# Two expert layers: the first down products ahead of the next token transposes, the first tokens ahead of the order of experts, a fifth place for weights

### What does this kernel compute?

```python
def hierarchical_moe(t, ...):          # first block; the second block's _hier_moe is alike
    ...                                # top group, then the top two experts in it, weights
    # per block of tokens of one expert e:
    #   h = silu(x @ w_gate[e]) * (x @ w_up[e]);  y = h @ w_down[e]
    ...

def reference(x, ...):
    x = first_block(x, ...)            # attention mixers, hierarchical_moe (32 experts, ff 256), norm
    return second_block(x, ...)        # token mixer, layer norm, _hier_moe (32 experts, ff 512), layer norm
```

### What was edited?

- `route_dve` is split. The row numbers of the first pairs move ahead of the order of experts, and the order becomes `order_dve`, which runs after `tokens_dve` has copied the first pair's tokens.
- In the first pair alone (`y_free` false) TensorE transposes the next pair's tokens after the down products, and VectorE copies them after its part of the results.
- SyncE reads the number of each reload just ahead of it, and waits for the order of experts only where a listed number is read; the reloads that begin with fixed places no longer wait for it.
- The first layer gets a fifth place for weights (the upper half of `yg` and half of `hT`), loaded with expert 4 behind expert 3. One of the arrays that picked rows moves from `yg` to `xgT` to clear it.
- The list is read back only after the order of experts is done, because both use the memory of `cmb`.

```diff
-                m.place.append(places(m.yg[:, NT, 0:D // 2] if layer == 1 else m.sg))
+                m.place.append(places(m.xgT[:, 1, 0:4, :].rearrange("p k t -> p (k t)") if layer == 1 else m.sg))
...
-                slots = ((in_stream(16384), in_stream(0), in_stream(6144), (stream[:, 12288:16384], flat(m.rows))) if layer == 1 else
+                slots = ((in_stream(16384), in_stream(0), in_stream(6144), (stream[:, 12288:16384], flat(m.rows)),
+                          (flat(m.yg[:, NT:, :]), flat(hT)[:, 0:n])) if layer == 1 else
...
             dve.tensor_copy(m.dest_i, m.dest.rearrange("p a b -> p (a b)")).then_inc(routed, 1)
+            for q in (1, 2):
+                dve.wait_ge(*after(numbered, m.past * 3 + q))
+                step(dve.tensor_scalar(m.first_f[:, q - 1:q], bank[6 - q][:, 0:1], float(SEQ), None, ALU.add))
+            dve.tensor_copy(m.first_i, m.first_f).then_inc(first_in[0], 1)
+
+        def order_dve(dve, m):
...
             dve.tensor_copy(m.blk_i, m.blk).then_inc(routed, 1)
-            for q in (1, 2):
-                dve.wait_ge(*after(numbered, m.past * 3 + q))
-                step(dve.tensor_scalar(m.first_f[:, q - 1:q], bank[6 - q][:, 0:1], float(SEQ), None, ALU.add))
-            dve.tensor_copy(m.first_i, m.first_f).then_inc(first_in[0], 1)
...
         def list_act(act, m):
             act.wait_ge(listed, 32 * NT * (m.past + 1))
+            act.wait_ge(routed, 2 * m.past + 2)
...
             def reload(moves):
-                moves = [(n, e(), slot) for n, e, slot in moves]
+                known = []
                 for n, e, slot in moves:
+                    known.append(e())
                     sp.wait_ge(m.gu_done, n)
-                    load_gate_up(sp, m, e, slot)
-                for n, e, slot in moves:
+                    load_gate_up(sp, m, known[-1], slot)
+                for (n, _, slot), e in zip(moves, known):
                     sp.wait_ge(m.d_done, n)
                     load_down(sp, m, e, slot)
 
             def listed_expert(n):
+                sp.wait_ge(routed, 2 * m.past + 2)
...
+            turns(body)
             need = blocks_needed(sp, m)
-            turns(body)
...
             def pair(i, b, slots, y_free, tokens):          # experts_pe
-                tokens()
+                if y_free:
+                    tokens()
                 turn_hidden_pe(pe, m, i)
...
                 if not y_free:
+                    tokens()
                     pe.wait_ge(*after(first_in, m.past * 3 + 2))
...
             def pair(i, y_free, tokens):                    # experts_dve
-                tokens()
+                if y_free:
+                    tokens()
...
                 if not y_free:
+                    tokens()
                     lists_dve(dve, m)
...
             tokens_dve(dve, m, 0, 0, 6)
+            order_dve(dve, m)
             scale_rows()
...
             for e in (2, 3):
                 load_expert(sp, moe1, e, e)
+            load_gate_up(sp, moe1, 4, 4)
+            sp.wait_ge(lg_done, 1)
+            load_down(sp, moe1, 4, 4)
```

More of the change, by code:

```diff
@@ L1112, in __init__ @@
                 m.y_out = [sem(f"y_out{i}") for i in range(2)] if layer == 1 else [y_out20, y_out21]
-                m.gu_in = ((gains_in, 112), (bias_in, 32), (w_pair_in[0], 24 * PAIRS), (w_pair_in[1], 24 * PAIRS)) if layer == 1 else [
+                m.gu_in = ((gains_in, 112), (bias_in, 32), (w_pair_in[0], 24 * PAIRS), (w_pair_in[1], 24 * PAIRS), (ident_in, 16)) if layer == 1 else [
                     (hg_in[c], 16 * G_HEADS) for c in range(3)]
-                m.down_in = [(x_in[i], 16) for i in range(NT)] if layer == 1 else [
+                m.down_in = [*((x_in[i], 16) for i in range(NT)), (gain_in, 16)] if layer == 1 else [
                     (hg_in[3], 16 * G_HEADS), (hg_in[4], 16 * G_HEADS), (ret_in[0], 16 * R_HEADS)]
@@ L1125, in spare_slots @@
                 if m.layer == 1:
-                    return (2 * b, q + 1), (2 * b + 1, q + 1)
+                    return tuple((2 - 2 * b + s, q - EXPERTS // 4 + 7 + b) for s in range(2))
                 return (0, i - PAIRS_MAIN + 12), (1, i - PAIRS_MAIN + 12)
@@ L1244, in route_dve, with step @@
             dve.tensor_copy(m.dest_i, m.dest.rearrange("p a b -> p (a b)")).then_inc(routed, 1)
+            for q in (1, 2):
[3 more added lines that the diff above has]
+        def order_dve(dve, m):
+            def step(ins):
+                ins.then_inc(*dve_own.up())
+                dve.wait_ge(*dve_own.now())
             step(dve.tensor_tensor(m.cmb, m.ove.unsqueeze(1).to_broadcast([P, SPARE, EXPERTS]),
@@ L1370, in further @@
                 next_spare((i - PAIRS_MAIN + ahead) * 2, [(i * 2 + s + 1, slot) for s, (slot, _) in enumerate(m.spare_slots(i, q, b))])
+            turns(body)
             need = blocks_needed(sp, m)
-            turns(body)
             for j in range(ahead):
-                next_spare(2 * j, [(2 * (PAIRS_MAIN - ahead + j) + s + 1, slot) for s, (slot, _) in enumerate(m.spare_slots(PAIRS_MAIN + j, EXPERTS // 4, j))])
+                next_spare(2 * j, [(LAST_BLOCK[max(p for p in range(EXPERTS) if p % m.n_slots == slot)] + 1, slot)
+                                   for slot, _ in m.spare_slots(PAIRS_MAIN + j, EXPERTS // 4, j)])
             spare(sp, need, further)
```

### What did one profiled run look like?

How to read it: one execution, slowest core, us unless ns; L and a number is a source line. 1 busy time by engine, 2 the same in 40 slices (tenths; PEclk the granted TensorE clock), 3 DMA queues, 4 the chain that set the end, 5 groups by cost and what they waited for, 6 DMA issues and landing times. The chain is left out here.

```text
span 2232.5 us, 22764 instructions
## 1 busy us (share of the span) xinstructions
PE 1989.7 (89%) x8560; PEld 1088.9 (49%) x8560; DVE 813.2 (36%) x1573; ACT 400.4 (18%) x691; POOL 137.9 (6%) x139
## 2 busy tenths in 40 slices
PE   7999998898877999999999999999988888788782
PEld 4553335554434666666568776666453233233230
DVE  3426524422114455555545454323243111111115
ACT  2335531010013232222211101111110000000000
POOL 0001010221110000000000000000002111011000
PEclk9999998899997999999999999999979999999896
DMA  8412103599967111111022223222349999999992
GB/s 231 154 34 88 47 10 147 210 419 417 417 272 228 57 56 56 47 56 34 19 65 77 72 65 122 75 75 75 132 196 357 425 427 424 425 426 425 426 381 116
DMA packets 169278, 434.73 MB, mean 195 GB/s; under 512 B 25741, under 2 KB 129933, under 8 KB 143852
## 3 DMA queue, kind: packets, MB, share of 16 engines
q1 hardware_dynamic: 158212, 417.52, 48.9%
q0 software_dynamic: 10864, 16.08, 2.1%
q10 hardware_dynamic: 120, 0.03, 0.0%
HBM read 428.44 MB, written 24.74 MB: 203 GB/s over the span
## 5 line engine op out<-in xcount | busy, mean ns | idle before, releaser
L1454 PE MATMUL bank<-stream,work 128*64 128x256 f32 (+1 forms) x960 | 328.6, 501 | 60.4 <-DMA stream<-in_w 32.1
L1455 PE MATMUL bank<-stream,work 128*64 128x256 f32 (+1 forms) x960 | 328.6, 501 | 0.0
L1615 PE MATMUL bank<-hT,stream 128*128 128x512 f32 x512 | 232.8, 598 | 0.7 <-ACT hT L1006 0.7
L1454 PEld LDWEIGHTS bank<-stream,work 128*64 128x64 f32 x960 | 136.8, 145 | 158.8 <-issue 75.1
L1558 DVE TENSOR_TENSOR work<-bank,work 64x512 f32<-64x512 f32 (+1 forms) x70 | 39.1, 559 | 425.0 <-ACT work L1513 425.0
L1455 PEld LDWEIGHTS bank<-stream,work 128*64 128x64 f32 x960 | 136.8, 145 | 85.1 <-issue 70.2
L1467 PE MATMUL bank<-stream,work 128*64 128x512 f32 x624 | 141.3, 597 | 32.0 <-DVE work L1561 31.9
L1615 PEld LDWEIGHTS bank<-hT,stream 128*128 128x128 f32 x512 | 94.3, 192 | 100.6 <-issue 99.5
L1513 ACT ACTIVATE work<-bank 64x512 f32<-64x512 f32 (+1 forms) x70 | 34.2, 489 | 488.0 <-PE bank L1455 488.0
L1937 PE MATMUL bank<-stream 128*128 128x256 f32 x480 | 113.0, 383 | 3.3 <-ACT work L1964 3.3
L2221 PE MATMUL bank<-work,stream 128*128 128x512 f32 x256 | 112.5, 592 | 0.0
(11 more groups left out here) (407 smaller groups left out, 2780.8 us busy)
## 6 DMA issues: line engine op xcount, KB each, us to landing
stream<-in_w SPq DMA_DIRECT2D x72, 2048.0 KB, 25.3
work<-in_w SPq DMA_DIRECT2D x20, 2048.0 KB, 26.7
stream<-in_w_in SPq DMA_DIRECT2D x68, 512.0 KB, 4.2
stream<-in_w_gate SPq DMA_DIRECT2D x32, 1024.0 KB, 19.6
stream<-in_w_up SPq DMA_DIRECT2D x32, 1024.0 KB, 24.8
stream<-in_w_down SPq DMA_DIRECT2D x24, 1024.0 KB, 23.6
hT<-in_w SPq DMA_DIRECT2D x10, 2048.0 KB, 29.9
stream<-in_w_in SPq DMA_DIRECT2D x16, 1024.0 KB, 5.3
```

The lines of the kernel that those rows point to most:

```text
L1454: pe.matmul(bank[2 + s][other:other + 64, 0:m.ff], tokens, m.wg[slot][:, k, :], start=k == 0, stop=k == KD - 1)
L1455: last = pe.matmul(bank[2 + s][mine:mine + 64, 0:m.ff], tokens, m.wu[slot][:, k, :], start=k == 0, stop=k == KD - 1)
L1615: last = pe.matmul(bank[4 + c % 2][:, :], w_hg[:, c, k, :], hT[:, k, :], start=k == 0, stop=k == KD - 1)
```

### How long did it take before?

| what | value |
|---|---|
| time, median of 3 runs | 2236.0 us (2230.77 to 2237.62) |
| the profiled execution: time, span | 2234.35 us, 2232.5 us |
| TensorE busy, share of the span | 1989.7 us, 89% |
| mean DMA rate over the span | 195 GB/s |
| slices with DMA at 9 tenths or more: first layer's experts | slices 9 to 11, 415 to 417 GB/s and more |
| the same for the second layer's experts | slices 32 to 39, up to 427 GB/s |
| one weight load, first layer / second layer | 1024 KB / 2048 KB |

### What happened to the run time?

The edit hardly moved the run time (-0.22%).

The change takes 2230.8 us (median of 20 runs) against 2236.24 us for the kernel before on the same chip: ratio 0.9978, 95% interval 0.9971 to 0.9985, about 5 us. The profiled execution after has a span of 2228.0 us, 4.5 us under the one before.

A forecast was written before the change was run, and what follows sets the result against it. Both expert layers were taken as bound by the stream of weights. From 2236.0 us, 12 us off the first layer and 6 us off the second gave 2218 us, range 2211 to 2228.

The forecast's parts named there:

- The fifth place, 7.6 us of stream: First layer's weight stream: a fifth place lets 3 x 1024 KB pass in the idle stretch, 7.6 us less at 412 GB/s.
- First products 5.3 us earlier, reload about 6 us forward: First layer: with the order of experts behind the tokens, first products begin 5.3 us earlier, bringing SyncE's first reload forward about 6 us.
- The stream of the first layer so ends 13.6 us earlier: First layer: early reload (about 6 us) and fifth place (7.6 us) together end the weight stream 13.6 us earlier; TensorE can follow.
- A gap of 1 to 2 us in the first pair: First layer's first pair: VectorE waits for the token list before copying the next tokens, which may open 1 to 2 us.
- The second layer's 6 us, passed on to the end: Second layer: the same move makes the reload 5.3 to 7 us earlier, adding no place; the stream passes 6 us on.
- The transposes behind the down products: First pair: putting the next tokens' transposes behind the down products takes only about 1 us from its way.
- The way to the slower side: Both layers: scatters, list and gathers land behind queued weights, second pair some 18 us late each, 2254 us; slower given 0.04.

### Why was the prediction wrong by 13 us?

**What it said.** The kernel was to take 2218 us: 12 us less from the first layer, by an earlier reload of weights and a fifth place for them, and 6 us less from the second, by the earlier reload alone. Measured were 2230.8 us against 2236.24 us, ratio 0.9978 (0.9971 to 0.9985).

**The main cause.** All that the change gains is the fifth place; the earlier first products gain nothing. With the fifth place alone taken out of the change, the kernel took 2237.97 us, ratio to before 1.0007 (0.9998 to 1.0016). They gain nothing because what follows them did not come earlier. In the first layer that is two things: the token list, and the signal that the second block's products are done (the reload that waits for it came 36.8 us after the routing's start before, 35.9 us after, though the first product came 5.6 us earlier). ScalarE reads that list back ahead of the first SiLU, and the read-back waits for GpSimd's scatters. Before, the read-back was released at 417.93 us, when the first products were nearly through. After, the products' records end at 412.8 us and the read-back is released at 420.58 us: TensorE stood 11.0 us in the first layer and 7.4 us in the second. With the SiLUs put ahead of the list's read-back 6.2 us of the 11.0 us remained, until the second block's signal, and 1.4 us of the 7.4 us. In the waits of TensorE over the first layer, the waits for copied tokens (the order of experts among them) fell by 4.0 us and those for weights by 6.2 us, and the wait for hidden rows rose by 11.1 us. In the second they fell by 4.0 and 4.2 us and rose by 7.0 us.

**Step by step.**

- *The fifth place, 7.6 us of stream:* held in the changed kernel: 7.2 us by the medians with and without it, 6.5 us by the ratios. With the SiLUs ahead of the list's read-back it was worth 4.4 us (2233.3 us with four places, 2228.93 us with five; the noise of such a difference is about 2 us). The kernel before with a fifth place and nothing else was not run. The idle stretch from 390 to 400 us carries 311 GB/s instead of 51.
- *First products 5.3 us earlier, reload about 6 us forward:* true for these two, and a little more. From the routing's start the first product went from 28.2 to 22.6 us and the first reload from 33.4 to 26.4 us; the granted clock was 1.00 from 400 to 410 us, as the prediction supposed. (The 7.3 us that the prediction reads between the cast of the destinations and the first products runs from the cast's end in the first layer and from its start in the second; from its end it is 7.1 us there, which changes nothing.)
- *"The stream of the first layer so ends 13.6 us earlier":* this is the step that failed. Only the first reload came forward. The second waits for the second block's products and was issued at 418.99 us (before, 420.82 us), and the third waits for the second pair, and was issued at 437.69 us (before, 431.16 us). The third hangs on the list, by way of the second pair; what held the second is open (below). From 420 to 440 us the stream moved 250 GB/s instead of 412 to 417, a loss of 3.3 MB against the 2.2 MB that the early reload had gained. With the fifth place, the first 100 us from the routing's start moved 314 GB/s instead of 302: 1.2 MB more, which is 2.9 us at 412 GB/s where 13.6 us were forecast.
- *A gap of 1 to 2 us in the first pair:* the mechanism was found, at the wrong engine and too small. It was placed at VectorE's copy of the list. ScalarE's wait came ahead of it, and the second pair began 7.5 us later in the first layer and 4.2 us later in the second, counted from the routing's start.
- *The second layer's 6 us, passed on to the end:* failed. In the first 100 us from its routing's start the stream moved 398 GB/s instead of 388, which is 1.0 MB, or 2.4 us at 425 GB/s, and the layer took 534.7 us instead of 534.5. In these profiles a lead of 3.0 us was still there at a late issue of weights (483.5 us after the routing's start instead of 486.5), and it was gone at the last one (504.5 and 504.3 us); between them TensorE's granted clock was 0.50 from 2138 to 2144 us, where before it was so from 2146 to 2149 us only. It is one profile a kernel, so that this is where the lead goes is not shown. The pause at the first pair does not account for it: with the SiLUs ahead of the list's read-back the second pair came 49.1 us after the routing's start (before, 54.2; the change, 58.4), and the layer still took 533.8 us. In no kernel of this study did the second layer take less than 533.8 us.
- *The transposes behind the down products:* the prediction gave them 1 us, and they are worth nothing that can be measured. With them alone put back the kernel took 2231.89 us (0.9983, 0.9972 to 0.9995).
- *The way to the slower side* (the list and the gathers land behind queued weights, and the second pair comes 18 us late in each layer) had the right mechanism in part, the list late beside early reloads, and the wrong size: 7.5 and 4.2 us of delay.

**How far ScalarE's order is the cause.** With the SiLUs put ahead of the list's read-back, the kernel with four places took 2233.3 us, about 4 us under the same without that edit (1.6 to 6.4); the change itself with that edit took 2228.93 us, 1.9 us less than the change and not told from it. In the profiles the first layer took 282.2 us with four places and 276.2 us with that edit besides; with five places 275.8 and 272.8 us. On the kernel before, the same edit gave 2235.15 us, ratio 1.0001: the order cost nothing until the products came ahead of the scatters. So ScalarE's order is the first of the waits and explains a part of what was missing, about 4 us with four places. Behind it stand the next, which end soon after: with the SiLUs first, the second block's products were signalled only at 419.33 us and the list was copied at 429.40 us; with the list's work put off to the second pair, TensorE waited 7.7 us for the second pair's gather, and the kernel took 2227.4 us (0.9965, 0.9951 to 0.9979). That is the most that any order brought, and it is not told apart from the SiLUs-first kernel's 2228.93 us.

**What the pause costs besides its length.** After its idle time TensorE ran at its lower clock level: granted clock 0.50 in 420 to 430 us (before, 1.00). The first layer's first down products took 6.38 us instead of 3.65 us, the second layer's 9.97 us instead of 7.09 us. In the first layer the wait of 11.0 us thus cost 11.0 + 6.38 - 3.65 = 13.7 us on the way to the second pair.

**What stays open.** In all six profiles with early products, the change's own and five others, SyncE's second reload, which waits for the second block's gate and up products, came 35.6 to 36.0 us after the routing's start, though the first products came at 22.6 to 23.4 us; in the kernel before it came at 36.8 us with first products at 28.2 us. In the changed kernel the last of their matmuls has its record at 412.42 us and the reload came at 418.99 us; in the kernel before the two were 420.39 and 420.82 us. The ends of matmuls are modelled in these records; what holds the signal was not found. As long as that stands, an order without any wait on the list would not free the first pair much earlier than before.

### What carries over to other kernels?

When an engine's first work is brought forward, list everything that its results need next, and the time at which each of those comes; what isn't brought forward too becomes the new wait, and the gain ends there. Look for waits on a DMA in the program of a compute engine: one that costs nothing while the data and the work end together (here 2235.25 us with it and 2235.15 us without) can hold everything behind it once the work is earlier (TensorE stood 11.0 us). A place more in a stream that runs dry in a known stretch hangs on no such chain to be filled, and here it carried the gain: 7.6 us forecast from its bytes at the stream's rate, 6.5 to 7.2 us measured. That size need not carry over: with the SiLUs first the same place was worth 4.4 us.

### What was not expected of the hardware?

The landing of small scatters beside a stream. The last scatter of the token list ended on GpSimd at 416.74 us before and landed at 417.93 us, 1.2 us later, with weights at rest; after, it ended at 416.05 us and the read-back it releases was issued at 420.58 us, 4.5 us later, with the first reload under way. In the second layer it was 4.6 us before, with SyncE's first reload issued only at 1693.77 us, shortly ahead of the landing, and 7.4 us after, with it issued at 1681.80 us. ScalarE's wait thus grew at both ends: the products came earlier and the list later. The Trainium skill, "DMA: Bandwidth & Descriptors", section "Issuing engines are not separate DMA queues", has it that transfers started by different engines end up on the same 16 DMA engines and interleave. The trace agrees, in that GpSimd's scatters land later by 3.3 us in the first layer and 2.8 us in the second once SyncE's loads run beside them. That the loads are the reason is read from these two profiles and was not tested by a run.

The chain of waits of after in the second layer shows the whole sequence on the way to the second pair (start us, length us, what):

```profile
1683.71 8.30 DMA token_list<-token,work
1692.03 0.54 ACTq L1318
1692.61 1.28 ACT L1525
...
1697.91 9.97 PE bank L1477 x32
1707.88 1.04 PE bank L1437 x8
...
1710.29 0.64 PE bank L1464
```

The last scatter and its landing are 8.30 us of 26.6 us, and the down products behind it, at the clock that the pause left, 9.97 us.
